# Attention in an encoder block: probabilities times values for two heads together, in alternating half-width matmuls

**Profile.** How to read it: one execution, slowest core, us unless ns; L and a number is a source line. 1 busy time by engine, 2 the same in 40 slices (tenths; PEclk the granted TensorE clock), 3 DMA queues, 4 the chain that set the end, 5 groups by cost and what they waited for, 6 DMA issues and landing times.

```text
span 1137.9 us, 13932 instructions
## 1 busy us (share of the span) xinstructions
PE 1046.8 (92%) x5144; PEld 481.2 (42%) x5144; DVE 315.2 (28%) x645; ACT 141.6 (12%) x244; POOL 17.8 (2%) x52
## 2 busy tenths in 40 slices
PE   8999999999999999999989899898989898989887
PEld 5888985343434343343323333332323232423222
DVE  4776533212121222212122121212121121212221
ACT  2266313000000010000000000000000000000000
POOL 2101000000000000000000000000000000000000
PEclk9999999999999999999999999999999999999999
DMA  9505859999999999999999999999999999999996
GB/s 333 184 24 211 325 180 400 387 415 418 418 373 403 417 418 418 418 416 418 418 419 418 418 418 418 418 417 417 418 417 418 417 417 418 417 417 418 418 419 263
DMA packets 91355, 432.25 MB, mean 380 GB/s; under 512 B 9841, under 2 KB 19106, under 8 KB 58562
## 3 DMA queue, kind: packets, MB, share of 16 engines
q1 hardware_dynamic: 91234, 431.80, 93.8%
q0 software_dynamic: 96, 0.11, 0.2%
HBM read 430.83 MB, written 1.05 MB: 380 GB/s over the span
## 4 chain that ended last, share of the span: by engine, by line
PE 45%; DMA 25%; SPq 23%; issue 3%; DVE 2%; ACT 1%; ACTq 0%; DVEq 0%
DMA W1B<-in_expert_w 22%; SPq L332 15%; PE bank L972 15%; PE bank L992 9%; PE bank L720 8%; SPq L326 7%; PE bank L872 2%; DMA W<-in_expert_w 2%; PE bank L939 2%; PE bank L1024 2%; PE bank L750 1%; PE bank L696 1%; DVE HT L1381 1%; ACT W1B L640 1%; PE bank L761 1%
## 5 line engine op out<-in xcount | busy, mean ns | idle before, releaser
L992 PE MATMUL bank<-W,W1B 128*64 128x512 f32 x1024 | 228.5, 596 | 31.6 <-ACT W1B L640 30.3
L972 PE MATMUL bank<-W1B,HT 128*64 128x512 f32 x1024 | 233.4, 598 | 22.2 <-DMA W1B<-in_expert_w 22.2
L972 PE MATMUL bank<-W,HT 128*64 128x512 f32 x1024 | 229.8, 597 | 11.0 <-DMA W<-in_expert_w 11.0
L1381 DVE TENSOR_SCALAR HT<-bank 128x512 f32<-128x512 f32 x32 | 22.1, 692 | 464.7 <-PE bank L972 464.7
L972 PEld LDWEIGHTS bank<-W1B,HT 128*64 128x64 f32 x1024 | 68.7, 136 | 178.4 <-issue 125.7
L992 PEld LDWEIGHTS bank<-W,W1B 128*64 128x64 f32 x1024 | 72.1, 137 | 169.9 <-issue 150.0
L972 PEld LDWEIGHTS bank<-W,HT 128*64 128x64 f32 x1024 | 69.4, 137 | 163.1 <-issue 122.8
L635 ACT ACTIVATE YB<-HT 128x512 f32<-128x512 f32 x32 | 20.2, 631 | 586.8 <-DVE HT L1381 586.8
L1024 PE MATMUL bank<-OT,YB 128*128 128x512 f32 x128 | 58.7, 601 | 13.3 <-DVE OT L1400 13.3
L1400 DVE COPY OT<-bank 64x512 f32<-64x512 f32 x32 | 21.9, 683 | 166.3 <-PE bank L992 166.3
L939 PEld LDWEIGHTS bank<-W1B,H 128*128 128x128 f32 x480 | 54.7, 192 | 12.2 <-issue 12.2
(11 more groups left out here) (212 smaller groups left out, 720.9 us busy)
## 6 DMA issues: line engine op xcount, KB each, us to landing
W1B<-in_expert_w SPq DMA_DIRECT2D x128, 1024.0 KB, 19.0
W<-in_expert_w SPq DMA_DIRECT2D x128, 1024.0 KB, 19.9
W<-in_expert_w SPq DMA_DIRECT2D x256, 512.0 KB, 18.9
W<-in_w_in SPq DMA_DIRECT2D x8, 1024.0 KB, 11.6
W<-in_w_in SPq DMA_DIRECT2D x2, 2048.0 KB, 18.0
W<-in_w_o SPq DMA_DIRECT2D x2, 2048.0 KB, 12.3
W1B<-in_w_in SPq DMA_DIRECT2D x1, 2048.0 KB, 24.7
W<-in_w_o_mla SPq DMA_DIRECT2D x1, 2048.0 KB, 7.8
```

The costliest lines, as they stand in the source:

```text
L972: last = pe.matmul(dst[g * CH:(g + 1) * CH, :], xT[:, k, a * CH:(a + 1) * CH], w1_of[a][:, k, at:at + 512], start=False, stop=True, skip_g ...
L992: last = pe.matmul(YP[i * CH:(i + 1) * CH, :], actT[:, q, g * CH:(g + 1) * CH], w2_sb[:, k, 512 * i:512 * i + 512], start=False, stop=True ...
L1381: dve.tensor_scalar(gate_sb, GATE[:, :], LIMIT, None, ALU.min).then_inc(gate_ready, 1)
```

**Timings so far.**

| | before |
|---|---|
| time, median of 3 runs | 1141.61 us (1139.94 to 1141.95) |
| profiled execution's own time | 1140.07 us |
| its span | 1137.9 us |
| TensorE busy | 1046.8 us, 92% |
| VectorE busy | 315.2 us, 28% |
| ScalarE busy | 141.6 us, 12% |
| DMA | 432.25 MB, mean 380 GB/s; 418 GB/s in most of the expert layer |
| instructions of the value product (line 770) | 32 records of 256 columns, from 66.1 to 99.0 us, 379 ns each at the median |
| TensorE, 60 to 66 us and 66 to 100 us | busy 6.00 and 34.00 us, granted clock 1.00 |
| TensorE and DMA, 200 to 1100 us | TensorE busy 824.49 of 900 us; DMA share 1.01, 415 GB/s |

**Task.**

```python
s = jnp.einsum('bhqd,bhkd->bhqk', q_blk, kt, preferred_element_type=jnp.float32) * scale
p = jax.nn.softmax(s, axis=-1)
return jnp.einsum('bhqk,bhkd->bhqd', p.astype(vt.dtype), vt)     # 8 heads, 64 value channels each
...
return dense_attention(q, k, v) @ w_o_mla
```

**Change tried.** One function makes both heads of a pair once both transposed probabilities are ready. For each key tile it issues the matmul of the even head (columns 0 to 63 of the array) and then that of the odd head (columns 64 to 127). It runs after the transposes of heads 2, 4 and 6 and once after those of head 7; heads 1, 3 and 5 have no value product behind their transposes. `o_mm` counts pairs, and ScalarE waits for the pair before it overwrites `prob_t[0]` for heads 2, 4 and 6.

```diff
--- before.py
+++ after.py
@@ -313,7 +313,7 @@
             load_gates(3)
 
             sp.wait_ge(yT_ready, CT)
-            sp.wait_ge(o_mm, HEADS)
+            sp.wait_ge(o_mm, HEADS // 2)
 
             def load_experts(c):
 
@@ -443,7 +443,7 @@
                 power(2 + 2 * t, 2, 3 + t)
             power(8, 32, 5)
 
-            pool.wait_ge(o_mm, HEADS)
+            pool.wait_ge(o_mm, HEADS // 2)
             link(pool.memset(rank[:, :, EXPERTS:], -1.0))
             for g in range(4):
                 i, rows_g = g % 2, slice(g * EXPERTS, (g + 1) * EXPERTS)
@@ -549,7 +549,7 @@
 
             def head_pair_out(i):
 
-                act.wait_ge(o_mm, 2 * i + 2)
+                act.wait_ge(o_mm, i + 1)
                 act.activation(oT[:, i, :], bank[7][:, 0:SEQ], ACT.Copy).then_inc(oT_ready, 1)
 
             conv_upper(6)
@@ -565,6 +565,9 @@
 
 
                 act.wait_ge(p_tr, h + 1)
+                if h >= 2 and h % 2 == 0:
+
+                    act.wait_ge(o_mm, h // 2)
                 act.activation(prob_t[h % 2], bank[6][:, :].rearrange("p (k s) -> p k s", s=SEQ), ACT.Copy).then_inc(pT_ready, 1)
                 if h % 2 == 0 and h:
                     head_pair_out(h // 2 - 1)
@@ -592,7 +595,7 @@
 
 
 
-            act.wait_ge(o_mm, HEADS)
+            act.wait_ge(o_mm, HEADS // 2)
             act.wait_ge(yT_ready, CT)
             gates_upper(2)
             upper(hT_parts[0], hT).then_inc(hT_up_ready, 1)
@@ -761,13 +764,15 @@
                     last = pe.matmul(bank[4 + h % 2][:, t * SEQ:(t + 1) * SEQ], qT[0:QK, h, t * P:(t + 1) * P], kT[0:QK, h, :], start=True, stop=True)
                 last.then_inc(s_mm, 1)
 
-            def head_out(h):
-                pe.wait_ge(pT_ready, h + 1)
-                if h >= 2 and h % 2 == 0:
-
-                    pe.wait_ge(oT_ready, h // 2)
+            def head_pair(i):
+
+                pe.wait_ge(pT_ready, 2 * i + 2)
+                if i >= 1:
+
+                    pe.wait_ge(oT_ready, i)
                 for k in range(TT):
-                    last = pe.matmul(bank[7][VH * (h % 2):VH * (h % 2) + VH, 0:SEQ], kvx[:, k, h, QK:KVX], prob_t[h % 2][:, k, :], start=(k == 0), stop=(k == TT - 1))
+                    for a in range(2):
+                        last = pe.matmul(bank[7][VH * a:VH * a + VH, 0:SEQ], kvx[:, k, 2 * i + a, QK:KVX], prob_t[a][:, k, :], start=(k == 0), stop=(k == TT - 1))
                 last.then_inc(o_mm, 1)
 
             def gates(d):
@@ -825,9 +830,9 @@
                     for k in range(TT):
                         last = pe.transpose(bank[6][:, k * SEQ + t * P:k * SEQ + (t + 1) * P], prob[h % 2][:, t, k * P:(k + 1) * P], ident[:, :])
                 last.then_inc(p_tr, 1)
-                if h >= 1:
-                    head_out(h - 1)
-            head_out(HEADS - 1)
+                if h >= 2 and h % 2 == 0:
+                    head_pair(h // 2 - 1)
+            head_pair(HEADS // 2 - 1)
 
             def branches(d):
 
```

**Estimate beforehand.** The prediction took TensorE to bound the attention, busy without a gap from 60 to 100 us. Savings of 0.45 and 1.0 less 0.15 gave 1.3 us, from 1141.6 to 1140.3 us, range 1138.6 to 1141.8.

**Outcome.** About level: a run takes 0.17% less time than it did.

The changed kernel takes 1138.47 us (median of 18 runs, 1137.50 to 1140.63), the kernel before in the same comparison 1140.43 us (18 runs, 1139.66 to 1141.95). The difference is 1.96 us; the ratio is 0.9983, 95% interval 0.9976 to 0.9989. It is faster, by about 0.17%. The three runs that the table of before rests on had a median of 1141.61 us, 1.2 us higher than the 18.

A forecast was written before the change was run, and what follows sets the result against it.

The forecast's parts named there:

- That the halves overlap: Attention's value product: two heads on different column halves run together, a pair taking 1.05 to 1.1 us against 2.02 us before.
- That this needs the alternation: Value product: the overlap was estimated from alternating halves only, 229.8 us for 1024 records, 224 ns each.
- What a removed product is worth: Attention, heads without their own product: a lone head's product takes 1.01 us; over three pairs 2.8 us before losses.
- First removed product: Head 0's product: TensorE then waits for VectorE's split of the next convolution group's weights; of 1.0 us, 0.45 stays.
- Third removed product: Between heads 4 and 6: ScalarE's wait for the pair delays head 6's normalisation by 0.6 us; gain nearly all lost.
- Last pair: End of the attention, heads 6 and 7: gains nothing, since it waits some 0.7 us for ScalarE's copy of head 7.
- That the saving reaches the end: Behind the attention: TensorE's gain starts the later gates, branches and expert stream earlier, so it reaches the end.
- the second: Heads 2 to 4 in the attention: they have slack and keep their gain, entered in the sum as 1.0 us.
- the 0.15 us taken off for longer pairs: Value product: 0.15 us subtracted from the sum for three pairs that last a little longer than one head.
- within 0.2%: Whole kernel's time: a change within 0.2%, chance 0.73, beside faster by over 0.2% at 0.21 and slower at 0.06.

**Why the prediction was right or wrong.**

**The main cause.** The change makes the attention shorter because the products of two heads, each on 64 of the 128 columns, now run at the same time: a pair passes in 1.01 us, the time of one head alone before. With both heads put on the same half of the columns, and the rest of the schedule kept, a pair took 1.87 us and the kernel 1142.46 us, against 1140.59 us of the kernel before in the same comparison. With the two halves kept and a wait set between the heads, two heads took 1.02, 0.04 and 1.08 us, and the kernel 1143.28 us. So the regrouping without the overlap makes the kernel slower. The overlap is worth 0.86 us a pair, 3.4 us over four pairs, and turns that into a gain of 1.96 us (1140.43 to 1138.47, 95% interval of the ratio 0.9976 to 0.9989). The rest of the 3.9 us by which the start of the gates moved in the first of these two runs is the second output copy that it needs.

**That the halves overlap: right, on a misread row.** The prediction compared 224 ns a record for alternating halves with 1.77 us for the eight records of heads 6 and 7, taken as eight records one behind the other. They were not: head 7's product waited for ScalarE's copy of head 7, which ended at 98.20 us, and its first record (the one of 430 ns) started at 98.3 us, beside head 6's last. From the kernel before, ScalarE's copy and the records of the product that run from 98.2 to 98.3 us:

```profile
97.60 0.60 ACT L568 ACTIVATE H<-bank 128x512 f32<-128x512 f32 x1 [2.85 <-PE bank L826]
...
L770 PE MATMUL bank<-H,W1B x3: 379/379/430, 98.0 to 98.3; 128*64 128x256 f32 x3
```

So 1.77 us was some 0.75 us until head 7 could start and then a lone head's 1.01 us. That it gave nearly the right price of a record, 221 ns where eight in one half start 216 ns apart, is luck.

**That this needs the alternation: not so.** The prediction had its evidence from alternating halves only. With all of the even head issued ahead of all of the odd one, the pair still took 1.02 us and the kernel 1138.69 us, against 1140.30 us of before. What was missing before was that the two heads' products were issued together with both operands ready. The Trainium skill ("TensorE: Matmul & The Clock Gate", Part 3, The mechanism) says that matmuls start and end strictly in program order. By that, the odd head would not have begun before the even head's last record had, some 0.7 us in. Two records started within the first 0.1 us of the pair, where the pair in one half showed one, and the 1.02 us leaves no room for eight in a row; the measurement decides. "TensorEngine Tiling (Array Packing)", Key Properties, in the Trainium skill says that different tiles of the array can load weights and multiply in parallel, which the trace bears out.

**What a removed product is worth: mis-sized.** The prediction counted the 1.01 us of the product itself and took 0.15 us off for pairs that would last longer than one head. The three pairs last as long as one head (1.01 us), and a head without a product saves 1.21 us (5.38 to 4.17 us from transposes to transposes). The extra 0.2 us lie at the two changes of width around the product, about 0.1 us each. The Trainium skill ("TensorEngine Tiling (Array Packing)", Key Properties) says that changing the tiling mode drains TensorE; the trace agrees with that, with 0.09 us on the way in and 0.10 us on the way out, but no run tests the drain by itself.

**First removed product, 0.45 us said to stay: 0.26 us did.** The wait was named rightly: VectorE's split of the next group's weights, behind a tile of the convolution. The arithmetic was not: of 1.01 us, a wait of 0.45 us leaves 0.55 us, and the 0.45 us that entered the sum is the wait itself. TensorE stood idle for 0.68 us. The prediction also left out what a start from idle costs: in the chain of waits the group took 3.14 us where it took 2.87 us, since its first record no longer overlaps the matmuls before it. With that convolution tile moved behind the next head the idle time was gone, the gates behind the attention started 0.96 us earlier, and the kernel took 1137.91 us.

**Third removed product, said to be nearly all lost: 0.39 us stayed.** Two things were wrong here. The normalisation of head 6 had been read as ending near 89.1 us, 0.62 us for each of its two instructions; its row says 0.62 us for both, so it ended at 88.58 us, 1.00 us ahead of the transposes in TensorE's timeline (89.58 us), where 0.65 us was assumed. Against TensorE's work it then came 0.56 us later, nearly the 0.6 us forecast, and with the slack read rightly the prediction's own rule would have kept 0.4 us. And its delay was put down to ScalarE's new wait for the pair. With four buffers for the transposed probabilities in place of two, which take that wait away, the idle time of TensorE fell from 0.65 to 0.54 us only: the copy of head 4 started at 81.70 us in place of 81.77 us, since ScalarE was busy until then with the exponentials of head 5, held up in turn, by the chain of waits, by a convolution tile on VectorE. No run moves that tile.

**Last pair, said to bring nothing: right.** TensorE waits 0.69 us for ScalarE's copy of head 7, and from the last transposes to the gates 2.29 us pass before and 2.30 us after.

**That the saving reaches the end: right.** In seven kernels the start of the second group of the gates, counted from the first scores of the attention, moved as the time did, both against the kernel before. The two agree to 0.34 us, while the 95% interval of each time reaches 0.7 to 1.1 us to either side:

| edit | gates | time |
|---|---|---|
| the change | -1.77 us | -1.96 us |
| all of the even head, then all of the odd | -1.74 us | -1.61 us |
| four buffers for the transposed probabilities | -1.87 us | -1.96 us |
| second convolution tile one head later | -2.73 us | -2.39 us |
| four buffers and the tile later | -2.85 us | -2.88 us |
| one half of the columns | +2.12 us | +1.87 us |
| a wait between the heads | +2.73 us | +2.69 us |

**The number.** 1.3 us was forecast; the trace has 0.26 + 1.21 + 0.39 less 0.09, 1.77 us, and the times 1.96 us. The terms that failed are the third removed product, put at nothing where 0.39 us stayed, the second, put at 1.0 us where it was 1.21 us, the 0.15 us taken off for longer pairs, which was nothing, and the first, put at 0.45 us where 0.26 us stayed. These sizes alone would have left the time inside the range of 1138.6 to 1141.8 us. The saving was subtracted, though, from a median of three runs, 1141.61 us, and the kernel before has 1140.43 us over 18 runs. So 1140.3 us was forecast and 1138.47 us measured, 0.13 us below the range. Of the 1.83 us between them 1.17 us is the level of before and 0.66 us the size of the saving. The chance went rightly to "within 0.2%", where a fall of 0.17% lies.

**What to carry to other kernels.**

Float32 products that use half of TensorE's columns should be issued when both halves have their operands ready; for two heads of two matmuls each, the order within the group was then free. What a removed product saves is read as the distance between the pieces around it, with the changes of shape on both sides, and what is kept of it is read from the other engines: list for each piece what releases it next, and count two merged instructions as one duration. A forecast below half a per cent needs the level of before from more than three runs.

**What the runs showed of the hardware.**

Half-width matmuls issued one head after the other, 64 columns each and of full depth, overlapped as fully as alternating ones (1.02 against 1.01 us a pair, and 1.87 us in one half). A change between full-width and half-width matmuls came with about 0.1 us each way (0.53 against 0.44 us behind transposes, 0.78 against 0.68 us behind a product). A group of 24 matmuls started from idle took 0.26 us more in the chain of waits than one that follows other matmuls (3.14 against 2.88 us): it loses the overlap with the work ahead of it, while its records run no slower.
